# The first transfers ordered by need, memory transposes inside the slots of the key map, and index keys and weights in one 128-column tile

**Trace summary.** The page is one execution under the profiler, slowest core; times in us unless marked ns, Lnnn a source line. Parts: engine busy times, 40 slices in busy tenths (PEclk is TensorE's granted clock), DMA queues, the critical chain, the costliest instruction groups (busy, mean ns, idle before and its releaser), DMA issues.

```text
span 2701.4 us, 45402 instructions
## 1 busy us (share of the span) xinstructions
PE 2636.7 (98%) x17940; PEld 2430.1 (90%) x17940; DVE 1577.5 (58%) x2101; ACT 1192.3 (44%) x1550; POOL 83.4 (3%) x66
## 2 busy tenths in 40 slices
PE   7999999999999999999999999998899999999997
PEld 6998889889899898898998999987799988999985
DVE  4544755555555455555754565656866654666655
ACT  5643445434344344533444454444544443444433
POOL 1000000000000000000000010003300000000000
PEclk9999999999999999999999999999999999999998
DMA  7654456566565565564444555564477755766652
GB/s 237 174 170 133 146 178 184 187 187 186 187 187 186 186 186 187 175 203 135 146 135 145 156 187 189 198 205 156 122 208 184 186 184 187 187 178 178 175 195 101
DMA packets 468051, 473.87 MB, mean 175 GB/s; under 512 B 9152, under 2 KB 384048, under 8 KB 466768
## 3 DMA queue, kind: packets, MB, share of 16 engines
q1 hardware_dynamic: 465632, 461.41, 56.3%
q0 software_dynamic: 2304, 10.82, 1.1%
HBM read 470.02 MB, written 2.10 MB: 175 GB/s over the span
## 4 chain that ended last, share of the span: by engine, by line
PE 94%; DVE 3%; ACT 1%; DMA 1%; issue 0%; SPq 0%; ACTq 0%; DVEq 0%
PE ps L624 19%; PE ps L626 19%; PE ps L625 19%; PE ps L643 11%; PE ps L644 11%; PE ps L645 11%; DVE w_lo L1845 1%; PE ps L1001 1%; PE ps L1056 1%; PE ps L1050 1%; DMA raw<-in_w_kv_mem 1%; PE ps L704 1%; ACT w_hi L1258 0%; PE ps L1021 0%; DMA region<-in_pool_w 0%
## 5 line engine op out<-in xcount | busy, mean ns | idle before, releaser
L1845 DVE TENSOR_TENSOR w_lo<-raw,w_hi 128x1024 fp32r<-128x1024 f32 (+1 forms) x876 | 1073.0, 1234 | 898.2 <-ACT w_hi L1258 895.3
L1258 ACT ACTIVATE w_hi<-raw 128x1024 fp32r<-128x1024 f32 (+1 forms) x876 | 913.9, 1050 | 1029.0 <-PE ps L626 529.7
L624 PE MATMUL ps<-xa,w_hi 128*128 128x256 f32 (+2 forms) x4048 | 1158.2, 286 | 14.1 <-DVE w_lo L1845 8.8
L626 PE MATMUL ps<-xa,w_lo 128*128 128x256 f32 (+2 forms) x4048 | 1145.9, 283 | 0.0
L625 PE MATMUL ps<-xa,w_hi 128*128 128x256 f32 (+2 forms) x4048 | 1142.5, 282 | 0.0
L624 PEld LDWEIGHTS ps<-xa,w_hi 128*128 128x128 f32 x4048 | 765.6, 189 | 25.5 <-issue 9.2
L625 PEld LDWEIGHTS ps<-xa,w_hi 128*128 128x128 f32 x4048 | 769.3, 190 | 1.3 <-issue 0.2
L626 PEld LDWEIGHTS ps<-xa,w_lo 128*128 128x128 f32 x4048 | 767.3, 190 | 0.0
L643 PE MATMUL ps<-w_hi,xb 128*128 128x512 f32 x1056 | 420.0, 398 | 0.2 <-DVE xb L2443 0.2
L644 PE MATMUL ps<-w_lo,xb 128*128 128x512 f32 x1056 | 417.7, 396 | 0.0
L645 PE MATMUL ps<-w_hi,xb 128*128 128x512 f32 x1056 | 417.5, 395 | 0.0
(11 more groups left out here) (276 smaller groups left out, 1686.7 us busy)
## 6 DMA issues: line engine op xcount, KB each, us to landing
raw<-in_mlp_w SPq DMA_DIRECT2D x128, 1024.0 KB
raw<-in_w_in SPq DMA_DIRECT2D x110, 1024.0 KB
raw<-in_w_ffn_in SPq DMA_DIRECT2D x176, 512.0 KB
raw<-in_w_ffn_out SPq DMA_DIRECT2D x40, 1024.0 KB
raw<-in_w_out SPq DMA_DIRECT2D x32, 1024.0 KB
raw<-in_w_kv_mem SPq DMA_DIRECT2D x8, 1024.0 KB
raw<-in_w_o_dsa SPq DMA_DIRECT2D x8, 1024.0 KB
raw<-in_w_o_moba SPq DMA_DIRECT2D x8, 1024.0 KB
```

What stands on the lines that cost most here:

```text
L624: nc.tensor.matmul(o, hi, x_hi, start=opens and ci == 0, stop=False)
L626: ins = nc.tensor.matmul(o, lo, x_hi, start=False, stop=closes and ci == 3)
L1258: return nc.scalar.activation(dst, src, ACT.Copy, **kw)
L1845: V.tensor_tensor(w_lo[:, ps_ % CUT, 0:n], raw[:, bs % RAW, n * half:n * half + n], w_hi[:, ps_ % CUT, 0:n].bitcast(F32), ALU.subtract).th ...
```

**Timings so far.**

| what | us |
|---|---|
| median of 3 runs | 2701.77 (2699.2 to 2702.32) |
| the profiled execution, its time | 2703.15 |
| the profiled execution, its span | 2701.4 |
| TensorE busy | 2636.7 (98%) |
| VectorE busy | 1577.5 (58%) |
| ScalarE busy | 1192.3 (44%) |

**Reference program.**

```python
# first block: u is the normed x behind 16 meta tokens, D_IN columns
proj = u @ w_in
q, k, v, r, glr, pu = jnp.split(proj, SPLIT_POINTS, axis=-1)   # glr has 16 columns
...
# second block: 256 columns of c_kv, 1024 of q_idx, 64 of k_idx, 16 of w_idx
proj = x @ w_in
q_dsa, c_kv, q_idx, k_idx, w_idx, q_m, k_m, v_m, ga, gb = jnp.split(proj, points, axis=-1)
c_kv = rms_norm(c_kv, kv_norm_g)
k_idx = layer_norm(k_idx, idx_k_norm_g, idx_k_norm_b)
...
logits = jnp.einsum('thd,sd->ths', qi, k_idx, preferred_element_type=jnp.float32) * idx_scale
score = jnp.einsum('th,ths->ts', wi.astype(jnp.float32) * w_scale, jax.nn.relu(logits))
...
# memory attention: keys and values of the memory
k, v = jnp.split(mem @ w_kv, 2, axis=-1)
```

**Modification.** Transfers: part 0 of the memory, then the first key block, then parts 1 and 2, the second block, part 3, the last two key blocks, and then x; before, all four parts came first and x stood between the second and the third key block. TensorE makes four memory turns before the first piece and the other four in the first two slots of the key map; the turns of the parameter rows and the norm of x move to later slots, and the transposes of x go three to a slot instead of two. The first three cuts follow the memory copies at other places. The gate-rank map and the map of index keys and weights load 128 columns (`single`) instead of 256, with pieces half as long; the index keys lie in rows 0 to 63 and the index weights in rows 64 to 79 of one tile, so `dsa` has 19 tiles. The second copy of the keys is made from the lower half to the upper.

```diff
@@ -85,7 +85,7 @@
     for name, blocks, tiles in (
         ("kvk", 4, 4), ("kvv", 4, 2), ("glr", 2, 1), ("v", 8, 8), ("qk", 8, 8), ("pu", 8, 8), ("r", 8, 8),
         ("out", 16, 8), ("mlp", UP_GROUPS * 32, UP_GROUPS * 24),
-        ("dsa", 20, 20), ("moba", 16, 16), ("mv", 8, 4), ("gate", 32, 32), ("o", 16, 32), ("out2", 16, 8),
+        ("dsa", 20, 19), ("moba", 16, 16), ("mv", 8, 4), ("gate", 32, 32), ("o", 16, 32), ("out2", 16, 8),
         ("qm", 4, 4), ("om", 4, 8), ("ffn", FF_GROUPS * (44 + 24), FF_GROUPS * (44 + 8)),
     ):
         ph[name] = Phase(blocks, tiles)
...
-        csq, ki = reg(5120, 2, SEQ), reg(5632, 2, SEQ)
+        csq, ki = reg(5120, 2, SEQ), reg(5632, SEQ)
...
+        ONE_TILE = [ph["glr"].b0, ph["glr"].b0 + 1, ph["dsa"].b0 + 2, ph["dsa"].b0 + 3]
...
-            for s in range(4):
+
+            def mem_part(s):
...
+            def single(b0, w, col):
+                for kb in range(2):
+                    load(b0 + kb, 0, [(raw[:, (b0 + kb) % RAW, 0:PIECE].rearrange("p (c n) -> p c n", c=8),
+                                       chunked(w)[:, 8 * kb:8 * kb + 8, col:col + P])])
+
...
-            for k in range(4):
-                if k == 2:
-                    for s in range(2):
-                        sp.dma_start(ht[:, s], x_v[:, s]).then_inc(x_in, 16)
+            for k, before in enumerate(((0,), (1, 2), (3,), ())):
+                for s in before:
+                    mem_part(s)
                 q, kb = k // 2, k % 2
                 load(b + k, 0, [(narrow(b + k), kvv[:, 8 * kb:8 * kb + 8, 256 * q:256 * q + 256])])
+            for s in range(2):
+                sp.dma_start(ht[:, s], x_v[:, s]).then_inc(x_in, 16)
             groups(ph["kvv"].b0, A["w_kv_mem_2"][0], 512, 1)
             w_in = A["w_in"][0]
-            pairs(ph["glr"].b0, w_in, C_GLR, 1)
+            single(ph["glr"].b0, w_in, C_GLR)
             pairs(ph["v"].b0, w_in, C_V, 4)
             pairs(ph["qk"].b0, w_in, C_Q, 4)
             pairs(ph["pu"].b0, w_in, C_PU, 4)
...
-            pairs(b + 2, w_in2, B_KI - IDX_D, 1)
+            single(b + 2, w_in2, B_KI)
...
-                                w = slice(256 * ci + P * u, 256 * ci + P * u + P)
+                                w = slice(P * ci, P * ci + P) if one else slice(256 * ci + P * u, 256 * ci + P * u + P)
...
-            for s in range(8):
+            def mem_turn(s):
...
-            pe.wait_ge(rows_in, 12 * 16)
-            for t in range(2):
-                bank_for_step(pe, ("vec", t))
-                done(nc.tensor.transpose(step_bank(("vec", t))[:, 0:P], rows[:, t, :], ident[:]))
+
+            for s in range(4):
+                mem_turn(s)
 
             def tokens():
 
-                yield from slots(7)
+                for s in range(4, 8):
+                    mem_turn(s)
+                    if s % 2:
+                        yield
+                yield
+                pe.wait_ge(rows_in, 12 * 16)
+                for t in range(2):
+                    bank_for_step(pe, ("vec", t))
+                    done(nc.tensor.transpose(step_bank(("vec", t))[:, 0:P], rows[:, t, :], ident[:]))
+                yield from slots(6)
                 for c in range(DC):
                     pe.wait_ge(normed, NORMED["n1"] + (3 if c < 8 else 6))
                     key = ("xT", c)
@@ -750,7 +768,7 @@
                     for tb in range(2):
                         ins = nc.tensor.transpose(b[:, X0 + tb * P:X0 + tb * P + P], x_norm[:, tb, c * P:c * P + P], ident[:])
                     done(ins)
-                    if c % 2:
+                    if c % 3 == 2:
...
-                wait_tile_taken(pe, ph["dsa"].t0 + 3)
+                wait_tile_taken(pe, ph["dsa"].t0 + 2)
                 key = ("wT", 0)
                 bank_for_step(pe, key)
                 for tb in range(2):
-                    ins = nc.tensor.transpose(step_bank(key)[:, tb * IDX_H:(tb + 1) * IDX_H], ki[0:IDX_H, 1, tb * P:tb * P + P],
-                                              ident[0:IDX_H, 0:IDX_H])
+                    ins = nc.tensor.transpose(step_bank(key)[:, tb * IDX_H:(tb + 1) * IDX_H], ki[IDX_D:IDX_D + IDX_H, tb * P:tb * P + P],
+                                              ident[IDX_D:IDX_D + IDX_H, IDX_D:IDX_D + IDX_H])
                 done(ins)
-                wait_tile_taken(pe, ph["dsa"].t0 + 2)
                 key = ("kmean", 0)
                 bank_for_step(pe, key)
-                done(nc.tensor.matmul(step_bank(key)[:, 0:SEQ], ones[IDX_D:P, :], ki[IDX_D:P, 0], start=True, stop=True))
+                done(nc.tensor.matmul(step_bank(key)[:, 0:SEQ], ones[0:IDX_D, :], ki[0:IDX_D], start=True, stop=True))
...
-            straight(f, 0, 6, from_xa(SEQ), SEQ, ready=turned("nfT"))
+            straight(f, 0, 1, from_xa(SEQ), SEQ, ready=turned("nfT"))
+            pair(f.b0 + 2, 0, f.t0 + 2, 0, from_xa(SEQ), SEQ, one=True)
+            for q in range(4):
+                pair(f.b0 + 4 + 2 * q, 0, f.t0 + 3 + 2 * q, 0, from_xa(SEQ), SEQ)
             finish()
             side[0] = index_side()
-            straight(f, 6, 4, from_xa(SEQ), SEQ)
+            for q in range(4, 8):
+                pair(f.b0 + 4 + 2 * q, 0, f.t0 + 3 + 2 * q, 0, from_xa(SEQ), SEQ)
             finish()
...
-            def cut(ps_, pd, n=PIECE):
+            def cut(ps_, pd, n=None):
 
                 bs, half = ps_ // 2, ps_ % 2
                 if ps_ >= pieces_end[0]:
                     return
+                if n is None:
+                    n = PIECE // 2 if isinstance(pd, int) and bs in ONE_TILE else PIECE
                 act.wait_ge(loaded[bs % RAW], pd * 4 + 32 * (bs // RAW + 1))
...
-                if s < AHEAD:
-                    cut(s, 0)
-            for t in range(2):
-                w = 96 if t == 0 else 98
-                take(("vec", t), lambda b: copy(vec[:, 96 * t:96 * t + w], b[:, 0:w]))
-            load_sqrt()
+                if s % 2 and s // 2 < AHEAD:
+                    cut(s // 2, 0)
 
             def tokens_side():
-                yield from slots(3)
+                yield from slots(4)
+                for t in range(2):
+                    w = 96 if t == 0 else 98
+                    take(("vec", t), lambda b: copy(vec[:, 96 * t:96 * t + w], b[:, 0:w]))
+                load_sqrt()
                 act.wait_ge(meta_in, 16)
                 nc.scalar.activation(meta_sq, meta_tok, ACT.Square, accum_out=n1s[0:META, 2:3]).then_inc(squares, 1)
-                yield
+                yield from slots(2)
                 act.wait_ge(x_in, 32)
                 for tb in range(2):
                     nc.scalar.activation(x_norm[:, tb], ht[:, tb], ACT.Square, accum_out=n1s[:, tb:tb + 1]).then_inc(squares, 1)
-                    yield
+                yield
                 stat_root("n1", n1s)
-                yield from slots(2)
+                yield from slots(3)
                 for t in range(2):
                     wait_step_taken(act, ("vec", t))
                 for c in range(DC):
                     act.wait_ge(step_done, steps[("xT", c)] + 1)
                     copy(xa[:, c, 0, :], step_bank(("xT", c))[:, 0:TOK], scale=vec[:, V_N1 + c:V_N1 + c + 1]).then_inc(turned_hi, 1)
-                    if c % 2:
+                    if c % 3 == 2:
                         yield
...
-            def dsa_place(j):
-                return ckv[:, j] if j < 2 else ki[:, j - 2] if j < 4 else qi[:, j - 4] if j < 12 else qd[:, j - 12]
-
+            def dsa_tiles(b, j, n):
+
+                def ev(ts, td):
+                    complete()
+                    for u in range(n):
+                        k = j + u
+                        dst = ckv[:, k] if k < 2 else ki if k < 3 else qi[:, k - 3] if k < 11 else qd[:, k - 11]
+                        free(V.tensor_tensor(dst, tile_ps(ts + u, SEQ), rsb[:, 0], ALU.mult), ts + u)
+                body(f.b0 + b, 0, f.t0 + j, 0, ev)
+
+            f = ph["dsa"]
             side[0] = latent_side()
-            straight(ph["dsa"], 0, 6, normalized_to(dsa_place))
+            dsa_tiles(0, 0, 2)
+            dsa_tiles(2, 2, 1)
+            for q in range(4):
+                dsa_tiles(4 + 2 * q, 3 + 2 * q, 2)
             finish()
```

More of the change, by code:

```diff
@@ L516, in _ @@
             for r0, src in ((V_IG - 96, A["idx_k_norm_g_2"]), (V_IB - 96, A["idx_k_norm_b_2"])):
-                pool.dma_start(rows[r0:r0 + 1, 1, IDX_D:2 * IDX_D], src).then_inc(rows_in, 16)
+                pool.dma_start(rows[r0:r0 + 1, 1, 0:IDX_D], src).then_inc(rows_in, 16)
                 n_rows += 1
@@ L542, in _ @@
             pool.wait_ge(kdup_ready, 1)
-            pool.dma_start(kdup[0:IDX_D], kdup[IDX_D:P]).then_inc(kdup_in, 16)
+            pool.dma_start(kdup[IDX_D:P], kdup[0:IDX_D]).then_inc(kdup_in, 16)
             pool.wait_ge(score_ready, 1)
@@ L981, in latent_side @@
                 pe.wait_ge(squares, SQS["kvar"] + 1)
```

(33 more changed lines are left out.)

**After the run.** The edit saved 0.62% of the run time.

| what | before | after |
|---|---|---|
| median, us | 2700.85 (2699.2 to 2702.32, 4 runs) | 2684.57 (2683.11 to 2686.32, 4 runs) |
| the profiled execution, its span | 2701.4 | 2681.4 |
| TensorE busy | 2636.7 | 2625.7 |

The ratio is 0.9938, with an interval of 0.9925 to 0.995: 16.3 us, or 0.6%, faster.

A forecast was written before the change was run, and what follows sets the result against it. TensorE, busy for 98% of the span, was taken as the limit, except at the start, where bytes are waited for. Sum: 2701.8 - 8 (start) - 5.2 (index stage) = 2688.5 us, range 2681 to 2696.

The forecast's parts named there:

- The first block's landing and the first matmul: Kernel start: first key block lands at 8.5 to 10 us, not 13.2; first matmul at about 12, some 10 us earlier.
- The start as a whole: Kernel start up to the token transposes: earlier first matmul, less turns moved into the stream, plus a smaller stall; 8 us gained.
- four memory turns in the stream: Key map: four of eight memory turns, 1.09 us each, move into TensorE's stream and give back about 3 us.
- the stall of 1.35 us ahead of the token transposes: At 34.8 to 48 us: this 1.35 us stall should shrink, but x landing later may take that back.
- The shared tile: Index stage: one of two tiles goes away, 48 matmuls or 5.7 us, nearly all on the path.
- a latent chain with less to hide under: Index stage: the latent chain has fewer microseconds of matmul to hide under, so 0.5 us is taken off the gain.
- the halved gate-rank transfers: Gate-rank map: its tile already used one half, so only transfers and splits shrink, off the path.
- The strongest way to slower: Key-value stage: late x, its squares block ScalarE's splits, TensorE starves 20 us; about 2708 us; chance of slower 0.03.

**Why the prediction was right, and where it was too small.**

**The outcome.** The forecast was 2688.5 us, faster, within 2681 to 2696; the kernel takes 2684.57. The main cause is the earlier first matmul. It runs at 11.74 us instead of 21.97, and at the first matmul behind the gate-rank map 11.04 us are gained. They are kept: with only the new start (order of transfers, memory turns in the slots, splits and norm moved) the kernel took 2691.62 us against 2702.04. The second cause is the 48 matmuls that the shared tile takes out of the index stage, 5.76 us: with only the shared tile and the narrower gate-rank loads the kernel took 2695.2 us.

**The first block's landing and the first matmul.** Forecast: the block at 8.5 to 10 us, the first matmul at about 12. Measured: split from 9.12 us on without a wait, matmul at 11.74. The time held, and so did the main reason, that what is asked for first sets the start: the queues moved 368 GB/s up to the first matmul, against 356 before. But the forecast let the split of the block end the wait. In the trace the split's low part ends at 11.44 us, and the matmul follows directly on two memory turns that had waited for their memory until 10.12; that both come within 0.3 us was luck. With the transfers in their old order and all else as changed the first matmul came at 15.31 us and the kernel took 2690.29; with the new order and all turns ahead of the key map it came at 19.28 us, behind the last memory part, and the kernel took 2689.7. Each alone leaves one of two waits; only both together take away both. With the old order the splits also stood behind more of the memory copies than before, so how much of its gain is due to the turns in the slots stays open.

**The start as a whole.** This is the term that was mis-sized: 8 us were counted and 11.04 measured. The forecast let four memory turns in the stream give back about 3 us, at 1.09 us for one turn before (four would be 4.4). In the stream two turns take 1.03 us and all four 2.06; the matmuls around them go at 0.12 us for 256 columns, where those behind the last turn of the kernel before went at 0.21. Of 10 us less 3 the forecast made 8, so it counted on about one microsecond from the stall of 1.35 us ahead of the token transposes, and it left open whether x, landing later, would take it back. x didn't: in the changed kernel TensorE waits for nothing from its first matmul of the key map to the one behind the gate-rank map. And behind that stall the kernel before had lost more, which the forecast missed: the granted clock fell to half from 48.35 to 51.76 us. TensorE's timeline of the kernel before, and the window of that stretch (columns as in the earlier trace rows):

```profile
47.39 0.23 PE L749 MATMUL ps<-ident,region 16*128 16x16 f32 x1 [1.35 <-DVE region L1949]
...
50.49 0.63 PE L645 MATMUL ps<-w_hi,xb 128*128 128x512 f32 x1
50.92 0.63 PE L643 MATMUL ps<-w_hi,xb 128*128 128x512 f32 x1
...
52.01 0.40 PE L643 MATMUL ps<-w_hi,xb 128*128 128x512 f32 x1
52.24 0.39 PE L644 MATMUL ps<-w_lo,xb 128*128 128x512 f32 x1
```

```profile
48.35:51.76 3.41, 3.41 (x10) 2.66 (x9) 3.41 (x7) 0.73 (x2) 0.00 (x0) 0.50 0.50 174
```

The pitch is 0.43 us in the fall and 0.23 after it, so eight matmuls cost 1.6 us more. The sum of rows is 10.23 (first matmul) - 2.06 (turns in the stream) + 1.35 (stall) + 1.6 (clock) = 11.1 us, against 11.04. The last two terms are read from the two traces; that the later slots for the norm of x took the stall away was not tried by itself. It leaves out small terms, such as the half pitch of the first matmuls of the key map, which lasted 2.28 us before and 1.64 after. And up to 0.7 of the 11.04 may be the execution's: with only the new start 10.36 us were gained at the same place, as the first matmuls stayed at half pitch for 3.35 us there and for 1.64 us with the whole change.

The page "TensorE: Matmul & The Clock Gate" of the Trainium skill states, in its Part 1 under "Wait — 56ns, not 53.3ns?", that matmuls of N columns start N ÷ 1.2 GHz apart on the cold array and N ÷ 2.4 GHz plus about 2.5 ns on the warm one. For the 512 columns here that is an estimate of 427 and 216 ns; the trace agrees with the first (0.43 us) and has 0.23 us for the second.

**The shared tile.** Forecast: 5.7 us of matmul, of which 0.5 was taken off for a latent chain with less to hide under. Measured: 5.76, and the only wait of that chain is 0.8 us in both kernels. The part taken off was not needed. That the halved gate-rank transfers would give nothing held for their own stage: from its first matmul to the one behind it, the kernel with only the shared tile and the narrower loads took 12.14 us, as before. (The forecast's sum of its terms is 2688.6 us, and not 2688.5.)

**The strongest way to slower.** The forecast's fear was that x lands late, that its two squares hold up ScalarE's splits and that TensorE starves for 20 us. The two squares do take some 4 us in one slot now, from 34.05 us on, but TensorE waits for nothing meanwhile: the split weights ahead of it last that long.

**What to carry to other kernels.**

At the start of a kernel, ask for each engine's first piece what its last operand is, and order the transfers and the work on the engines both: here the new order with all turns first, and the old order with the turns in the slots and the splits moved, each left about half of the gain on the table, as the other's wait took its place. Look also at what stands behind a wait in an engine's own order: in the kernel before ScalarE's memory copies stood behind a split that waited for its weights. A tile that is half empty costs a TensorE-bound kernel its full count of matmuls, while halving the bytes of a stage whose matmuls stay the same gave nothing in that stage. When a short stall of TensorE is priced, look at the clock behind it: in the kernel before 1.35 us of idling was followed by 1.6 us lost at half rate.

**What the runs showed of the hardware.**

- At the start the full pitch came at different times behind the first matmul of the key map. With memory turns right up to that matmul it came 1.64 us after it in the changed kernel and 3.35 us after it in the kernel with only the new start; with the old order of transfers, after 6.26 us of idling, 4.86 us after it. As the first two did the same work ahead of it, the runs don't show that the idling made the third one late. The column of the granted clock reads 1.00 over all these stretches, so here the pitch of the matmuls has to be read, 0.21 us against 0.12 for 256 columns.
- In both kernels with the old start (the kernel before and the one with only the tile and the narrower loads) 1.35 us of idling ahead of the token transposes was followed by a stretch at half rate: the granted clock is 0.50 from 48.35 to 51.76 us in the kernel before. In the changed kernel, which has no such stall, it is 1.00 from 37 to 60 us.
- The wait for the pooling weights, outside the change, differs from kernel to kernel: 5.2 us before, 3.4 after, 3.3 with only the shared tile and the narrower gate-rank loads, 5.1 with only the new start. TensorE's timelines at the first matmul behind it, of the kernel before and then of the kernel after:

```profile
271.64 0.58 PE L624 MATMUL ps<-xa,w_hi 128*128 128x256 f32 x1 [5.23 <-DMA region<-in_pool_w]
```

```profile
258.72 0.39 PE L634 MATMUL ps<-xa,w_hi 128*128 128x256 f32 x1 [3.36 <-DMA region<-in_pool_w]
```

  Around that wait the kernel before ran 6.8 us at half clock and the kernel after 3.4. Of the 20.0 us between the two profiled spans 2.7 arise there. The kernel with only the tile and the narrower loads gained 2.8 us at the same place. What differs is the transfer of these weights, from its issue to its landing: 8.3 us before and 8.2 with only the new start, both with the wide gate-rank loads; with the narrow ones 6.4 (only the tile), 6.5 (after), 6.5 (all turns ahead of the key map) and 7.7 (old order of transfers). With one profile of each kernel it stays open whether the narrower loads or the execution makes this.
- From 24.5 to 37.6 us the queues moved 392 GB/s with one core at work. The page "DMA: Bandwidth & Descriptors" of the Trainium skill, in its section Specifications, gives about 358 GB/s as the limit of memory for one core, half of what a stack gives two; in its section Measured it says that each gets about that when both stream. The measurement, of one core at work, is above it.
